# Two gathered tables: the order of their turns, and where the next turn's picks stand

## The chip, the cores and the metric

One core of one Trainium2 chip runs the whole program. The metric is the device time of one execution in microseconds, the median of several runs.

## The reference, cut to what matters

Two transformer blocks on 256 tokens of width 1024. Everything but the last layer, a product-key expert layer called `peer`, lies before the change. For each token and each of 8 heads it takes the 16 best of 128 x 128 experts, by the top 16 of two lists of 128 scores and then the top 16 of the 256 sums. Each picked expert has one row of 1024 numbers in a first table (u) and one in a second (v):

```python
v1, i1 = lax.top_k(s1, PEER_TOPK)
v2, i2 = lax.top_k(s2, PEER_TOPK)
cand = (v1[..., :, None] + v2[..., None, :]).reshape(PEER_CHUNK, PEER_HEADS, PEER_TOPK * PEER_TOPK)
best, pos = lax.top_k(cand, PEER_TOPK)
g = jax.nn.softmax(best, axis=-1)
a = jnp.einsum('chkd,cd->chk', u_tab[eidx], xc)
wgt = (jax.nn.gelu(a.astype(jnp.float32)) * g).astype(xc.dtype)
return jnp.einsum('chk,chkd->cd', wgt, v_tab[eidx])
```

So for 256 tokens 128 rows of u and 128 rows of v each are fetched: each u row is multiplied with its token (a dot), each v row is added to the token's output with its weight.

## The kernel before, in words

Tokens lie on the 128 partitions, in two halves t = 0, 1. The 128 picks of a half are cut into 4 groups of 32 picks (two heads), which makes 8 groups j = 0..7 (t = j // 4). One gather fetches the rows of one pick for the 128 tokens of a half: 128 rows of 4 KB, 512 KB. A **turn** is the 32 gathers of one table for one group; `TURNS` (L40) is the list of the 16 turns, and GpSimd issues all 512 gathers in this order (L1200 to L1215, the gather itself L1212). Before, the list runs u0, u1, v0, u2, v1, u3, ..., u7, v6, v7: the u rows are two groups ahead of the v rows.

Buffers: 29 row buffers of 128 x 1024 (`ROWBUFS`), plus a few places that are free only in the first turns. `ROW_ORDER` (L241) gives the places of the first 62 gathers by hand; after that a gather takes the buffer used longest ago, that of 29 gathers earlier. Before a gather into a used buffer, GpSimd waits for the reader of its old row (L1210): `dotted` for a u row, `summed` (TensorE) or `added` (VectorE) for a v row. Some buffers wait once for a bank of TensorE's query projections (`room_reader`). Before the first gather of a u turn GpSimd waits for `rowid_ready` (L1205), the row numbers of that group.

VectorE runs, for each group: `picks_of(j)` (L2241: top 16 lists, L2188 to L2193; the sums, L2203; the row numbers, up to L2233, and the shift for the softmax, L2250), `dots_of(j)` (L2263: one multiply-and-sum over 1024 numbers for each u row, L2274; a small copy, L2281, then says that they are ready), `weigh(j)` (L2283: waits for ScalarE's exp, L1500, and gelu, L1505, and makes the 32 weights), and `diagonals_made(j, q)` (L2257 to L2260: 8 diagonal matrices 128 x 128 in one instruction, four times a group). TensorE sums the v rows (`sum_rows`, L1040, matmuls L1058) with the diagonal as the stationary operand and two matmuls of 512 columns for a row; it waits for each row and for the diagonals. In group 6 the odd rows, and in group 7 all odd rows but the last, whose first half alone is also VectorE's, are added by VectorE instead (`on_vector`, L257, `add_rows`, L2294); for group 7 ScalarE makes the diagonals (L1515). Diagonals of group j may be written only when the sums of group j - 1 have read the old ones, those of group 0 only when the last scores are done (they lie in the queries' memory).

The order on VectorE is written out (L2342 to L2374). Before, `picks_of(1)` stands in the dots of group 0, `picks_of(2)` behind the dots of group 1, and from then on `picks_of(j + 2)` behind `weigh(j)`; the four diagonal blocks of group j - 1 are made between the dots of group j (`diagonal_blocks`, L278). The adds of groups 6 and 7 come last. `into_residual(t)` adds the finished half to the residual, `final_norm(t)` writes its output.

Of the kernel before, what the change touches and what calls it, by code (L numbers as in the profile page):

```python
# [36 lines left out]
PICKS = PH * PTOP  # L37
ROWBUFS = 29
GROUP = 32
TURNS = [("u", 0), ("u", 1), ("v", 0), ("u", 2), ("v", 1), ("u", 3), ("v", 2), ("u", 4), ("v", 3), ("u", 5), ("v", 4),  # L40
         ("u", 6), ("v", 5), ("u", 7), ("v", 6), ("v", 7)]
LAST = 7
MADE = 8
EPS = 1e-6
# [44 lines left out]
def build(nc, A, out):  # L89
    ctx = ExitStack()  # L90
    with ctx:
# [146 lines left out]
        rowbufs += [scratch[:, 1, :]]  # L238
        assert len(rowbufs) == ROWBUFS
        rowbufs += [scratch[:, 0, :], arena1[:, 2048:3072], arena1[:, 3072:4096], arena2[:, 2048:3072], arena2[:, 3072:4096]]  # L240
        ROW_ORDER = [*range(10), 32, 33, 30, 31, 10, 11, *range(8), 28, 29, 8, 9, *range(12, 20), 10, 11, *range(8), 28, 29, 8, 9, *range(20, 24), *range(12, 16), *range(24, 28)]  # L241
        g2row, flrow = arena1[:, 0:1024], arena1[:, 1024:2048]
        finaljunk = actT[:, :, :].rearrange("p c t -> p (c t)").rearrange("p (a d) -> p a d", d=D)
        diag = arena2[:, :].rearrange("p (i c) -> p i c", c=P)
# [8 lines left out]
        def row_place(table, j, i):  # L253
            b, use, before_ = row_of[TURNS.index((table, j)) * GROUP + i]
            return b, use
# [13 lines left out]
        def row_reader(n):  # L269
# [4 lines left out]
            if on_vector(j, i):  # L274
                return "added", adds_to(j, i)
            return "summed", sums_to(j, i)

        def diagonal_blocks(j):  # L278
            return (range(MADE - 1, GROUP, MADE) if j else range(13, 29, 4)) if j < LAST else ()

        def row_sem(b):

# [1287 lines left out]
        def _(dve):  # L1570
# [670 lines left out]
            def picks_of(j):  # L2241
                t, g = j // 4, j % 4
                best_of(t, (2 * g, 2 * g + 1), f"{g}")
                rows_of_table(t, (2 * g, 2 * g + 1))
                shift_of(j)
# [3 lines left out]
                b3 = best[:, t, 2 * g:2 * g + 2, :]  # L2249
                v(V.tensor_tensor(gates_of(j), b3, b3[:, :, 0:1].to_broadcast([P, 2, PTOP]), ALU.subtract), "best_shift")  # L2250

            def diagonals_made(j, q):

                t, i0 = j // 4, MADE * q
                k = GROUP * (j % 4) + i0
                if j:
                    dve.wait_ge(ev("summed"), sums_to(j - 1, i0 + MADE - 1))  # L2257
                elif q == 0:
                    full(dve, f"ks{NT - 1}3")
                V.tensor_tensor(diag[:, i0:i0 + MADE, :], rep_(ident[:, :], 1, [P, MADE, P]), rep_(gates[:, t, k:k + MADE], 2, [P, MADE, P]),  # L2260
                                ALU.mult).then_inc(ev("diag_ready"), 1)

            def dots_of(j, picks=range(GROUP)):  # L2263
# [6 lines left out]
                for i in picks:  # L2270
                    b, use = row_place("u", j, i)
                    k = GROUP * (j % 4) + i
                    dve.wait_ge(row_sem(b), row_count(b, use))
                    V.tensor_tensor_reduce(rowbufs[b], rowbufs[b], x, 1.0, 0.0, ALU.mult, ALU.add,  # L2274
                                           dots[:, t, k:k + 1]).then_inc(ev("dotted"), 1)
                    if j and i in diagonal_blocks(j - 1):
                        diagonals_made(j - 1, diagonal_blocks(j - 1).index(i))
                if picks[-1] < GROUP - 1:
                    return
                dve.wait_ge(ev("dotted"), GROUP * j + picks[-1] + 1)  # L2280
# [72 lines left out]
            pn_rows(1)  # L2353
            dots_of(0, range(5, 8))
            half_out("pn", 1, modsc[:, 2, :], mod[:, 24:32, 0])
            dots_of(0, range(8, 10))
            picks_of(1)
            dots_of(0, range(10, GROUP))
            weigh(0)
            for j in range(1, LAST + 1):  # L2360
                dots_of(j)
                if j == 1:
                    picks_of(2)
                if j == 5:
                    into_residual(0)
                if j == 7:
                    final_norm(0)
                weigh(j)
                if j + 2 <= LAST:
                    picks_of(j + 2)  # L2370
            add_rows(LAST - 1)
            add_rows(LAST)
            into_residual(1)
            final_norm(1)  # L2374

# [27 lines left out]
```

## Time and profile before

| | us |
|---|---|
| median of 3 runs (lowest, highest) | 1710.25 (1706.31, 1710.44) |
| the profiled execution, its own time | 1713.17 |
| its span | 1711.3 |
| gathers: first issue, last issue | 937.88, 1693.60 |

A timeline line gives start, duration, engine, line, instruction, its operands and the idle time of the engine before it, with what ended it. Short names: PE is TensorE, PEld its weight loads, DVE VectorE, ACT ScalarE, POOL GpSimd. "issue" means that the profile shows nothing that was waited for, "remote" another core or an unknown queue. Of the page, the parts that matter are these: the last 18 of the 40 slices (42.8 us each) are the gathers.

```profile
span 1711.3 us, 16826 instructions
PE 1435.8 (84%) x6088; PEld 798.8 (47%) x6088; DVE 952.1 (56%) x2069; ACT 244.9 (14%) x435; POOL 519.4 (30%) x541
...
PE   7999989999999999999999567927768576767566
...
DVE  4979753232323222555454687675858576663844
...
POOL 3000000000000000000000546576676767676773
...
DMA  9776959999999999844240987899999999999996
```

### The profile page before, as it was taken

The numbers are of one execution on the slowest core, as the hardware profiler recorded it, in microseconds if no ns is written. First come the engines' busy times: TensorE is split into PE (matmuls) and PEld (weight loads), VectorE is DVE, ScalarE is ACT, GpSimd is POOL, SyncE is SP. The second block draws the span as 40 slices with busy tenths as digits, with TensorE's granted clock in tenths as the row PEclk, the third lists the DMA queues.
The fourth block names the chain that finished last, engine by engine and source line by source line (L and its number), as shares of the span: only waits on it lengthen the run. The fifth ranks groups of instructions, "written<-read, shape, count | busy, mean of one in ns | idle before, by whom it ended". The sixth has DMA issues, their size and how long they took to land.

```text
span 1711.3 us, 16826 instructions
## 1 busy us (share of the span) xinstructions
PE 1435.8 (84%) x6088; PEld 798.8 (47%) x6088; DVE 952.1 (56%) x2069; ACT 244.9 (14%) x435; POOL 519.4 (30%) x541
## 2 busy tenths in 40 slices
PE   7999989999999999999999567927768576767566
PEld 6878454343434343488877465403323232222222
DVE  4979753232323222555454687675858576663844
ACT  3134241010100111301062001000000000010001
POOL 3000000000000000000000546576676767676773
PEclk9999999999999999999999788968878788888897
DMA  9776959999999999844240987899999999999996
GB/s 303 281 273 215 339 247 429 424 429 428 428 429 429 428 429 428 314 150 146 98 136 11 387 316 278 309 399 385 354 394 340 396 346 396 352 390 351 377 410 240
DMA packets 135350, 565.33 MB, mean 330 GB/s; under 512 B 11513, under 2 KB 17446, under 8 KB 122748
## 3 DMA queue, kind: packets, MB, share of 16 engines
q1 hardware_dynamic: 60668, 295.66, 43.4%
q0 software_dynamic: 74416, 268.84, 41.1%
q8 instruction: 32, 0.52, 0.1%
q14 instruction: 26, 0.21, 0.0%
q10 hardware_dynamic: 208, 0.09, 0.0%
HBM read 563.49 MB, written 1.06 MB: 330 GB/s over the span
## 4 chain that ended last, share of the span: by engine, by line
PE 56%; DVE 25%; issue 8%; POOL 4%; DMA 3%; another core or an unknown queue 2%; ACT 1%; SPq 0%; POOLq 0%; DVEq 0%; ACTq 0%
PE psum L426 47%; DVE ring L2274 8%; PE psum L1058 7%; POOL ring L1212 4%; DVE arena L1671 3%; DVE arena L1725 2%; DVE arena L2260 1%; DMA ring<-in_ada_w_dram 1%; DVE qT L2190 1%; DVE qT L2188 1%; DMA ring<-in_peer_v_dram,attnT 1%; DVE tok L2274 1%; DMA ring<-in_w_in_dram 1%; DVE kdup L2188 1%
## 5 line engine op out<-in xcount | busy, mean ns | idle before, releaser
L1058 PE MATMUL psum<-ring,arena 128*128 128x512 f32 x740 | 369.4, 647 | 181.4 <-DMA ring<-in_peer_v_dram,attnT 111.8
L426 PE MATMUL psum<-ring,arena 128*64 128x512 f32 (+1 forms) x1552 | 340.4, 594 | 1.4 <-DVE arena L1951 1.4
L1058 PEld LDWEIGHTS psum<-ring,arena 128*128 128x128 f32 x740 | 150.4, 206 | 396.4 <-issue 290.5
L1212 POOL DMA_INDIRECT dft<-in_peer_u_dram,attnT x11 | 11.7, 1060 | 926.4 <-DVE attnT L2233 922.7
L426 PE MATMUL psum<-actT,ring 128*128 128x256 f32 (+1 forms) x1424 | 266.1, 347 | 19.1 <-issue 15.3
L426 PEld LDWEIGHTS psum<-actT,ring 128*128 128x128 f32 x1424 | 236.4, 195 | 48.6 <-issue 23.9
L2274 DVE CUSTOM_DVE_ANT_0 ring<-ring,psum 128x1024 f32<-128x1024 f32 x203 | 236.8, 1216 | 22.2 <-issue 14.6
L1212 POOL DMA_INDIRECT ring<-in_peer_u_dram,attnT x203 | 199.5, 983 | 128.3 <-issue 58.3
L1212 POOL DMA_INDIRECT ring<-in_peer_v_dram,attnT x211 | 207.0, 981 | 68.9 <-issue 61.1
L426 PEld LDWEIGHTS psum<-ring,arena 128*64 128x64 f32 (+1 forms) x1552 | 109.1, 137 | 217.3 <-issue 203.8
L1993 DVE TENSOR_TENSOR arena<-arena,psum 128x512 f32<-128x512 f32 x16 | 16.9, 1059 | 203.9 <-PE psum L426 203.9
L1505 ACT ACT_TABLE_LOAD x8 | 10.3, 1283 | 508.0 <-issue 342.2
L426 PEld LDWEIGHTS psum<-arena,scratch 128*128 128x128 f32 x544 | 63.4, 192 | 13.0 <-issue 13.0
L426 PE MATMUL psum<-arena,scratch 128*128 128x128 f32 x544 | 67.8, 278 | 0.0
L426 PE MATMUL psum<-tok,arena 128*128 128x512 f32 x128 | 59.2, 605 | 0.0
L426 PE MATMUL psum<-ring,tok 128*128 128x512 f32 x128 | 55.8, 594 | 0.6 <-DVE tok L1806 0.6
L2017 DVE TENSOR_TENSOR resid<-resid,psum 128x512 f32<-128x512 f32 x64 | 44.1, 689 | 13.8 <-PE psum L426 13.8
L2011 DVE COPY tok<-psum 128x512 f32<-128x512 f32 x16 | 11.1, 692 | 72.9 <-PE psum L426 72.9
L2307 DVE SCALAR_TENSOR_TENSOR scratch<-ring,attnT,scratch 128x1024 f32<-128x1024 f32 x25 | 32.1, 1285 | 32.9 <-DMA ring<-in_peer_v_dram,attnT 31.6
L1671 DVE SCALAR_TENSOR_TENSOR arena<-arena,colsB 128x256 f32<-128x256 f32 x120 | 47.9, 480 | 0.1
L1058 PE MATMUL psum<-tok,arena 128*128 128x512 f32 x68 | 36.4, 666 | 9.6 <-issue 9.1
L1951 DVE TENSOR_TENSOR arena<-psum,xgain 128x1024 f32<-128x1024 f32 x17 | 20.8, 1225 | 37.0 <-PE psum L426 37.0
(423 smaller groups left out, 1446.7 us busy)
## 6 DMA issues: line engine op xcount, KB each, us to landing
ring<-in_w_gate_dram SPq DMA_DIRECT2D x32, 2048.0 KB, 11.9
ring<-in_w_up_dram SPq DMA_DIRECT2D x32, 2048.0 KB, 15.9
ring<-in_w_down_dram SPq DMA_DIRECT2D x32, 2048.0 KB, 14.9
ring<-in_w_in_dram SPq DMA_DIRECT2D x15, 2048.0 KB, 13.8
ring<-in_ada_w_dram SPq DMA_DIRECT2D x12, 2048.0 KB, 15.7
ring<-in_w_out_dram SPq DMA_DIRECT2D x4, 2048.0 KB, 7.9
ring<-in_peer_wq_dram SPq DMA_DIRECT2D x4, 2048.0 KB, 11.7
ring<-in_w_attn_out_dram SPq DMA_DIRECT2D x2, 2048.0 KB, 7.9
```

What stands on the lines that cost most here:

```text
L426: return nc.tensor.matmul(o, lhsT, rhs, start=(k == 0), stop=(k == n - 1))
L1058: last = nc.tensor.matmul(psum[:, 4 + 2 * t + n, :], diag[:, i, :], rowbufs[b][:, n * 512:(n + 1) * 512], start=j % 4 == 0 and i == 0, sto ...
L1212: pool.indirect_dma_start(out=rowbufs[b], out_offset=None, in_=tab, in_offset=bass.IndirectOffsetOnAxis(ap=rowid[:, j // 4, k:k + 1], axis ...
L1671: V.scalar_tensor_tensor(yT[:, c, :], vpad[:, c, j:j + T], w, yT[:, c, :], ALU.mult, ALU.add).then_inc(ev("tap"), 1)
L1725: v(V.scalar_tensor_tensor(acc, w, scT[:, k, 0:1], acc, ALU.mult, ALU.add), "ada_summed" if done else None)
L1951: V.tensor_tensor(xT, psum[:, 0:2, :].rearrange("p b (k c) -> p (b k) c", k=4), rep_(xgain[:, :], 2, [P, KD, BOTH]), ALU.mult).then_inc(ev ...
L2017: V.tensor_tensor(r, r, psum[:, MIX_BANK[n, t], :], ALU.add).then_inc(ev("mixed"), 1)
L2188: step(V.max(vals[:, 8 * r:8 * r + 8], src))
L2190: step(V.max_index(idx[:, 8 * r:8 * r + 8], vals[:, 8 * r:8 * r + 8], src))
L2260: V.tensor_tensor(diag[:, i0:i0 + MADE, :], rep_(ident[:, :], 1, [P, MADE, P]), rep_(gates[:, t, k:k + MADE], 2, [P, MADE, P]), ALU.mult). ...
L2274: V.tensor_tensor_reduce(rowbufs[b], rowbufs[b], x, 1.0, 0.0, ALU.mult, ALU.add, dots[:, t, k:k + 1]).then_inc(ev("dotted"), 1)
L2307: V.scalar_tensor_tensor(acc, rowbufs[b], w, acc, ALU.mult, ALU.add).then_inc(ev("added"), 1)
```

## The change

The list of turns becomes u0, v0, u1, v1, ..., u7, v7, so that the v rows of a group are gathered straight behind its u rows. The places of the first gathers written out by hand are adapted. On VectorE the picks of group j + 1 now stand behind the weights and the diagonals of group j; `picks_of(1)` moves from among the dots of group 0 to behind `weigh(0)`. The four diagonal blocks of a group are made in one go after its weights, no longer between the dots of the next group. The adds of group 6 stand behind the picks of group 7 instead of behind everything. The residual of the first half is made in group 4 instead of group 5. What is summed by which engine stays, and so does the number of gathers, dots, diagonals, sums and adds.

```diff
--- before.py
+++ after.py
@@ -37,8 +37,7 @@
 PICKS = PH * PTOP
 ROWBUFS = 29
 GROUP = 32
-TURNS = [("u", 0), ("u", 1), ("v", 0), ("u", 2), ("v", 1), ("u", 3), ("v", 2), ("u", 4), ("v", 3), ("u", 5), ("v", 4),
-         ("u", 6), ("v", 5), ("u", 7), ("v", 6), ("v", 7)]
+TURNS = [(table, j) for j in range(8) for table in "uv"]
 LAST = 7
 MADE = 8
 EPS = 1e-6
@@ -238,7 +237,7 @@
         rowbufs += [scratch[:, 1, :]]
         assert len(rowbufs) == ROWBUFS
         rowbufs += [scratch[:, 0, :], arena1[:, 2048:3072], arena1[:, 3072:4096], arena2[:, 2048:3072], arena2[:, 3072:4096]]
-        ROW_ORDER = [*range(10), 32, 33, 30, 31, 10, 11, *range(8), 28, 29, 8, 9, *range(12, 20), 10, 11, *range(8), 28, 29, 8, 9, *range(20, 24), *range(12, 16), *range(24, 28)]
+        ROW_ORDER = [*range(10), 32, 33, 30, 31, 10, 11, *range(8), 28, 29, 8, 9, 10, 11, *range(12, 16), *range(8), 28, 8, 9, *range(16, 20), 10, 11, 12, 13, *range(20, 28)]
         g2row, flrow = arena1[:, 0:1024], arena1[:, 1024:2048]
         finaljunk = actT[:, :, :].rearrange("p c t -> p (c t)").rearrange("p (a d) -> p a d", d=D)
         diag = arena2[:, :].rearrange("p (i c) -> p i c", c=P)
@@ -274,9 +273,6 @@
             if on_vector(j, i):
                 return "added", adds_to(j, i)
             return "summed", sums_to(j, i)
-
-        def diagonal_blocks(j):
-            return (range(MADE - 1, GROUP, MADE) if j else range(13, 29, 4)) if j < LAST else ()
 
         def row_sem(b):
 
@@ -2249,7 +2245,12 @@
                 b3 = best[:, t, 2 * g:2 * g + 2, :]
                 v(V.tensor_tensor(gates_of(j), b3, b3[:, :, 0:1].to_broadcast([P, 2, PTOP]), ALU.subtract), "best_shift")
 
-            def diagonals_made(j, q):
+            def diagonals_made(j):
+
+                for q in range(GROUP // MADE):
+                    diagonal_block(j, q)
+
+            def diagonal_block(j, q):
 
                 t, i0 = j // 4, MADE * q
                 k = GROUP * (j % 4) + i0
@@ -2273,8 +2274,6 @@
                     dve.wait_ge(row_sem(b), row_count(b, use))
                     V.tensor_tensor_reduce(rowbufs[b], rowbufs[b], x, 1.0, 0.0, ALU.mult, ALU.add,
                                            dots[:, t, k:k + 1]).then_inc(ev("dotted"), 1)
-                    if j and i in diagonal_blocks(j - 1):
-                        diagonals_made(j - 1, diagonal_blocks(j - 1).index(i))
                 if picks[-1] < GROUP - 1:
                     return
                 dve.wait_ge(ev("dotted"), GROUP * j + picks[-1] + 1)
@@ -2353,23 +2352,22 @@
             pn_rows(1)
             dots_of(0, range(5, 8))
             half_out("pn", 1, modsc[:, 2, :], mod[:, 24:32, 0])
-            dots_of(0, range(8, 10))
+            dots_of(0, range(8, GROUP))
+            weigh(0)
             picks_of(1)
-            dots_of(0, range(10, GROUP))
-            weigh(0)
+            diagonals_made(0)
+            add_rows(0)
             for j in range(1, LAST + 1):
                 dots_of(j)
-                if j == 1:
-                    picks_of(2)
-                if j == 5:
+                if j == 4:
                     into_residual(0)
                 if j == 7:
                     final_norm(0)
                 weigh(j)
-                if j + 2 <= LAST:
-                    picks_of(j + 2)
-            add_rows(LAST - 1)
-            add_rows(LAST)
+                if j < LAST:
+                    diagonals_made(j)
+                    picks_of(j + 1)
+                add_rows(j)
             into_residual(1)
             final_norm(1)
```

## Rows read from the trace of the kernel before

**Rows 1.** Windows: length, busy us of PE, PEld, DVE, ACT, POOL; clock, DMA share, GB/s.

```profile
1242.00:1283.00 41.00, 27.40 (x55) 11.56 (x56) 22.23 (x60) 3.02 (x4) 31.12 (x33) 0.79 1.01 396
1283.00:1333.00 50.00, 34.88 (x73) 14.46 (x72) 42.00 (x89) 0.00 (x0) 32.72 (x32) 0.81 0.92 339
...
1262.00:1287.00 25.00, 16.45 (x33) 6.17 (x31) 4.07 (x20) 0.00 (x0) 18.82 (x20) 0.81 1.03 409
```

**Rows 2.** Timeline of GpSimd (start, us, what, idle before it), 937 us to the end.

```profile
937.88 1.03 POOL L1212 DMA_INDIRECT dft<-in_peer_u_dram,attnT  x1 [922.73 <-DVE attnT L2233]
...
1045.99 0.95 POOL L1212 DMA_INDIRECT ring<-in_peer_u_dram,attnT  x1 [8.21 <-PE psum L426]
...
1107.32 0.94 POOL L1212 DMA_INDIRECT tok<-in_peer_u_dram,attnT  x1 [11.50 <-DVE attnT L2233]
...
1194.72 0.94 POOL L1212 DMA_INDIRECT ring<-in_peer_u_dram,attnT  x1 [0.30 <-issue]
...
1291.84 1.07 POOL L1212 DMA_INDIRECT ring<-in_peer_u_dram,attnT  x1 [5.23 <-issue]
...
1553.73 0.94 POOL L1212 DMA_INDIRECT dft<-in_peer_u_dram,attnT  x1 [0.30 <-issue]
...
1605.01 0.94 POOL L1212 DMA_INDIRECT ring<-in_peer_v_dram,attnT  x1 [0.30 <-DVE attnT L2274]
...
1673.26 0.94 POOL L1212 DMA_INDIRECT ring<-in_peer_v_dram,attnT  x1 [0.30 <-issue]
...
1693.60 0.94 POOL L1212 DMA_INDIRECT scratch<-in_peer_v_dram,attnT  x1 [0.30 <-issue]
```

**Rows 3.** Timeline of VectorE, a set of picks, free (1108 to 1123 us).

```profile
1108.18 0.49 DVE L2188 MAX8 qT<-arena 128x8 f32<-128x128 f32 x2
...
1113.07 0.76 DVE L2203 TENSOR_TENSOR spec<-qT 128x256 f32<-128x256 f32 x2
...
1122.47 0.18 DVE L2233 CAST attnT<-attnT 128x32 int32<-128x32 f32 x1
```

**Rows 4.** Timeline of VectorE, end of the dots of turn u3, then the set picked behind them.

```profile
1257.14 0.08 DVE L2274 DVE_READ_ACCUMULATOR2_ANT attnT<- 128x1 f32 x1
...
1260.35 0.49 DVE L2188 MAX8 qT<-arena 128x8 f32<-128x128 f32 x2
...
1291.68 0.76 DVE L2203 TENSOR_TENSOR spec<-qT 128x256 f32<-128x256 f32 x2 [3.91 <-remote]
...
1300.90 0.18 DVE L2233 CAST attnT<-attnT 128x32 int32<-128x32 f32 x1
```

**Rows 5.** Timeline of TensorE, the sums of v0 (first line) and v2.

```profile
1060.85 6.11 PE L1058 MATMUL psum<-ring,arena 128*128 128x512 f32 x8 [10.66 <-DMA ring<-in_peer_v_dram,attnT]
...
1252.61 21.21 PE L1058 MATMUL psum<-ring,arena 128*128 128x512 f32 x48
...
1280.39 1.01 PE L1058 MATMUL psum<-ring,arena 128*128 128x512 f32 x1 [1.79 <-issue]
```

**Rows 6.** Windows of VectorE's crawling and free dots; timeline of the end of the crawling ones.

```profile
1136.00:1186.00 50.00, 26.75 (x56) 11.36 (x57) 31.01 (x49) 0.00 (x0) 34.69 (x36) 0.75 1.00 388
1217.00:1257.00 40.00, 22.92 (x49) 9.74 (x48) 39.97 (x67) 0.00 (x0) 28.01 (x30) 0.79 0.97 371
...
1189.50 0.15 DVE L2281 COPY st<-epscol 128x1 f32<-128x1 f32 x1 [3.70 <-remote]
...
1195.79 0.19 DVE L2292 TENSOR_TENSOR attnT<-attnT 128x32 f32<-128x32 f32 x1 [1.21 <-DVE attnT L2289]
```

**Rows 7.** VectorE's weigh of turn 0; the chain that ended last (start, us, what).

```profile
1031.06 0.19 DVE L2292 TENSOR_TENSOR attnT<-attnT 128x32 f32<-128x32 f32 x1 [10.51 <-ACT attnT L1505]
...
1693.60 6.18 DMA scratch<-in_peer_v_dram,attnT
```

**Rows 8.** VectorE's adds, by line, from 980 us on.

```profile
L2307 DVE SCALAR_TENSOR_TENSOR scratch<-ring,attnT,scratch 128x1024 f32<-128x1024 f32 x25 | 32.1, 1285 | 32.9 <-DMA ring<-in_peer_v_dram,attnT 31.6 <-issue 1.3
```

## The prediction

> **What bounds the kernel now.** I read the slices of the page first. Up to about 937 us the program is untouched by the change. From there on GpSimd issues 512 gathers of 128 rows (512 KB each), 16 turns of 32, and the DMA line stays near full while no compute engine does. So I went to the windows by turn [rows 1]: in a turn of the second table (v2, 41 us) the DMA moves 396 GB/s, in a turn of the first (u4) 339 over 50 us instead of 40. Then GpSimd's own timeline [rows 2]. The gathers start at 937.88, and one follows another after 1.25 us as long as nothing is waited for. The reader should see where it waits: up to turn v0 on TensorE's query and score banks (five waits of 3 to 9 us, the last the 8.21 us before 1045.99), then 11.50 us for the row numbers of turn u2, and from u3 on a few waits of 1 to 5 us at the head of each u turn. u3 starts at 1194.72 and u7 at 1553.73: four pairs of turns in 359.0 us, so **89.8 us for a pair**, against 64 x 1.25 = 80.0 with no wait. In the long undisturbed run from 1605.01 to 1673.26 there are 54 gaps in 68.25 us, 1.264 us each, so the true floor of a pair is 80.9 us. The last gather is issued at 1693.60 and the span ends at 1711.3: a tail of 17.7 us.
>
> Who makes GpSimd wait? A gather into a used buffer waits until the row of 29 gathers earlier has been read. In a u turn that was a v row, so it waits on TensorE's sums. TensorE runs freely for 21 us in v2 and then falls to one matmul in 2.8 us [rows 5]. VectorE does the same at the same time, in the picks: a set of picks takes 14.9 us when undisturbed (1108.18 to 1123.08), but 41.0 us from 1260.35 to 1301.31 [rows 3, 4]; two more sets behind it, of the same pattern, took 45.8 and 46.1. I call this **the crawl**: each instruction comes 1.4 us or more after the last, for reasons the profile puts down to "issue" or "remote". It has two marks. It begins after GpSimd has issued for some 25 to 35 us without a pause, with the DMA at its ceiling (409 GB/s in the crawling stretch from 1262 to 1287 [rows 1]), and it ends some 5 us after GpSimd stops: the pause of 5.23 us begins at 1286.61, and VectorE runs freely from 1291.68 [rows 2, 4]. It hits dots too: 23 dots and 3 diagonals took 50 us from 1136 to 1186, 1.92 us each, while from 1217 to 1257 VectorE had 39.97 us of work in 40, 32 dots and 4 diagonals: 1.11 us each [rows 6].
>
> **Part 1, the order u0 v0 u1 v1 ...** The number of gathers, their sizes, the 29 buffers and the split between TensorE and VectorE stay. What changes is the price of lateness. Before, the row numbers of a turn were picked two turns ahead (only u2 was late, by 11.50 us). Now u(j+1) stands behind v(j), and its numbers are picked only after weigh(j), which needs the last dot of u(j). So GpSimd stands still at the head of each u turn until that chain is done, if it is longer than the 40 us of v(j). Behind the waiting gather on GpSimd's queue stand all later gathers; nobody else issues any.
>
> **Part 2, one pair of turns in the new order**, from the first gather of u(j) at 0:
> - GpSimd ends issuing v(j) at 64 x 1.25 = 80 (80.9 at 1.264).
> - The last u row is issued at about 39 and lands by 46 (the last gather of the program starts at 1693.60 and ends a wait of 6.18 us on its landing [rows 7]). Free dots keep up (1.14 against 1.25 us), so the dots end near 47.
> - From the last dot to the first pick: 1257.22 to 1260.35, 3.1 us [rows 4]. Four diagonal blocks follow now in one go, a pitch of 1.14 us, 4.6 us. Before, they lay between the dots. Picks can start at 55.
> - Picks in the crawl: the first part, up to L2203, took 31.3 us (1260.35 to 1291.68; in the two sets of the same pattern 28.4 and 34.5), against 4.9 us free; the second part, L2203 to the row numbers, takes 9.4 us when free [rows 3, 4]. From 55 the first part ends at 83 to 90, when GpSimd has stopped (80) and the engines are free again (86). The second part ends at 95.
> - If the dots crawl as well, from about 30 on: 13 of them at 1.92 us instead of 1.25 end at 55, weigh takes 6 to 10 us (1189.50 to 1195.98, after 3.70 us of waiting [rows 6]), the diagonals 8, the picks begin at 75, advance a few instructions by 86 and need some 12 more: 98.
> So the pair takes between 94 and 100; I take **97 us**, nearer the second case, since the pause of 14 to 17 us at the head of the turn is the only one and the crawl of [rows 6] began 29 us after such a pause (1107.32). That is 7.2 us worse than 89.8. TensorE is not late: its sums of v(j) start near 68 at the latest, run 20 picks or so by 86 and the rest by 97 at 0.87 us a pick (21.21 us for 24 picks [rows 5]), and u(j+1) asks only for the fourth of them first. What goes: the u turns' waits on v sums (about 8 us a pair), which this pause swallows.
>
> **Part 3, the start.** u0 is unchanged. Picks 1 no longer stand between the dots of turn 0, but the weights of turn 0 wait for ScalarE, which does the gelu just before 1031.06 behind the query and score copies; VectorE was idle 10.51 us there [rows 7]. So they are no earlier: 1031, and picks 1, 14.9 us when free [rows 3], take 1031 to 1046, in a stretch where GpSimd waits for banks anyway. The diagonals of turn 0 need the last score matmul and stay at 1051.64. v0.29 needs v0.0 summed, u1.0 needs v0.3: TensorE starts near 1053, and 8 matmuls take 6.11 us (its row at 1060.85 [rows 5]), so u1.0 goes at about 1059.5. The 97th gather is then issued at 1059.5 + 32 x 1.25 = 1099.5, against 1107.32: **a gain of 7.8 us**.
>
> **Part 4, the end.** u7.0 starts at 1059.5 + 6 x 97 = 1641.5. Odd rows of v6 are added by VectorE, now right after picks 7: 16 adds of 1.285 us [rows 8] run 20.6 us, and u7.0 waits for the second, 2.6 us. Then 63 gaps of 1.26 us: last issue at 1723.5, tail 17.7: 1741.2. The dots of turn 7 begin 20.6 us late and catch up 0.11 us each when free; the adds of v7 (15.5 x 1.285 = 20 us) then still fit beside its gather. If those dots crawl (22 x 1.92 = 42 us from about 1674), weigh comes at 1726, the adds end at 1747 instead of 1700.62 + 30 = 1731, up to 17 us more. Before, VectorE's adds did not crawl in this stretch but TensorE did, so I take 5 of the 17: **span 1746**. The residual of the first half (2.8 us) moves from turn 5 to turn 4 and the final norm stays: in a turn whose chain is the bound it costs its 2.8 us, inside the 94 to 100. The profiled execution took 1713.17 for a span of 1711.3, and the median of three is 1710.25, so span less 1.05: **1745 us**.
>
> **A rule against this.** By the Trainium skill, page "SBUF — State Buffer", section on who interferes with whom, a DMA never contends with a compute engine. By that rule the picks should take their free 14.9 us beside the gathers and the time would be that of the first rival. The crawling picks of 41 to 46 us [rows 4] don't bear it out here.
>
> **Rivals.**
> - *No crawl in the new order* (faster): the chain ends at 55 + 14.9 = 70, before GpSimd is through v(j), and a pair takes 80.9. Then 1059.5 + 485.4 + 2.6 + 79.4 + 17.7 = 1644.6, time 1643. For it: the floor is real and the chain is short when free. Against: all three sets picked behind 20 us of unbroken gathering crawled, and the new order breaks off less. 0.08.
> - *A mild crawl* (faster or level): it comes later or costs half, picks end at 84 to 91, a pair takes 85 to 92: from 1745 - 12 x 6 = 1673 to 1715. For it: the picks behind weigh 1 (1197 to 1217 us) crawled only for their first third, since GpSimd had short pauses there. 0.14.
> - *The end and the dots crawl in full* (slower still): pair 100 and 17 us at the end: 1745 + 18 + 12 = 1775. It decides once the crawl starts within 30 us of each restart. 0.14.
> - *The pause takes the crawl's place without changing the sum*: pair 90 to 93, where the break-even lies (1745 - 35 = 1710 at 91.2). 0.04 of the chance lies within 0.3%, which is about what a measurement of this kernel can tell.
> The forecast, pair 94 to 99, has 0.60 (1727 to 1757). Range 1698 to 1775: it leaves out the no-crawl case and half of the mild one. Faster 0.19, same 0.05, slower 0.76.
>
> **What would show it.** Right: from u2 on, one wait of 12 to 18 us for the row numbers (VectorE, L2233) ahead of each u turn, none in the u turns; pairs of 94 to 99 us; picks that take 20 to 45 us and run free only from 5 us after GpSimd stops; the 97th gather near 1100. Wrong: waits under 8 us at the turn heads or picks near 15 us (crawl misjudged), or GpSimd waiting on dots or sums inside the turns.

## The result and the profile after

The changed kernel takes 1742.37 us (median of ten runs, 1727.29 to 1746.18) against 1709.65 for the kernel before beside it (ten runs, 1706.31 to 1720.02): ratio 1.0166, 95% interval 1.0130 to 1.0201. It is slower, by 33 us; forecast were 1745 in total and 1746 for the span. The profiled execution took 1747.04 with a span of 1745.2, that of before 1713.17 and 1711.3: 33.9 us more span. The ten runs fall into two groups, three at 1727 to 1730 us and seven at 1740 to 1746; the profiled execution goes with the upper one, 4.7 us above the median. What parts the groups is not known.

First the page of the kernel after: its head, and of its costliest groups that of TensorE's sums out of the ring buffers (records, busy us, mean ns).

```profile
span 1745.2 us, 16826 instructions
...
L1054 PE MATMUL psum<-ring,arena 128*128 128x512 f32 x742 | 355.7, 632 | 226.0 <-issue 200.4
```

All lines of the page move by four: the gather is L1208 now (L1212 before), the sums are L1054, the row numbers L2229. GpSimd's timeline of the kernel after (start, us, what, idle before it) answers to [rows 2]. The first gathers of v1 and of the u turns stand here, one gather inside u1, one wait inside u4, the wait in v6 and the last gather:

```profile
1059.56 0.94 POOL L1208 DMA_INDIRECT idft<-in_peer_u_dram,attnT  x1 [1.28 <-PE psum L1054]
...
1079.66 0.94 POOL L1208 DMA_INDIRECT ring<-in_peer_u_dram,attnT  x1 [0.78 <-PE psum L1054]
...
1112.11 0.95 POOL L1208 DMA_INDIRECT ring<-in_peer_v_dram,attnT  x1 [0.30 <-issue]
...
1153.96 0.94 POOL L1208 DMA_INDIRECT ring<-in_peer_u_dram,attnT  x1 [0.30 <-issue]
...
1254.62 0.94 POOL L1208 DMA_INDIRECT ring<-in_peer_u_dram,attnT  x1 [11.42 <-DVE attnT L2229]
...
1350.07 0.95 POOL L1208 DMA_INDIRECT ring<-in_peer_u_dram,attnT  x1 [10.01 <-DVE attnT L2229]
...
1386.79 0.95 POOL L1208 DMA_INDIRECT tok<-in_peer_u_dram,attnT  x1 [4.58 <-remote]
...
1436.74 0.94 POOL L1208 DMA_INDIRECT ring<-in_peer_u_dram,attnT  x1 [0.30 <-issue]
...
1534.99 0.94 POOL L1208 DMA_INDIRECT ring<-in_peer_u_dram,attnT  x1 [8.89 <-DVE attnT L2229]
...
1628.28 1.87 POOL L1208 DMA_INDIRECT ring<-in_peer_v_dram,attnT  x1 [9.93 <-DVE scratch L2304]
...
1631.77 1.02 POOL L1208 DMA_INDIRECT scratch<-in_peer_u_dram,attnT  x1 [0.30 <-issue]
...
1714.11 1.77 POOL L1208 DMA_INDIRECT ring<-in_peer_v_dram,attnT  x1 [0.30 <-issue]
```

The reader should see three things. (1) The new wait is there: 11.42, 10.01 and 8.89 us for the row numbers ahead of u3, u4 and u6, but none ahead of u2 and u5. (2) Waits stay inside the u turns. In u1 they are TensorE's: nearly all through it a gather goes every 1.72 us instead of 1.25, each 0.78 us behind the sum that it waits for. From u2 on they are not. u2 to u6 hold 4.6 to 8.9 us each (4.58 above), but the row whose place the gather takes had then been summed 5 to 25 us before. The gather at 1386.79 takes the place of the thirtieth row of v3, and TensorE was through with all of v3 at 1374.7 (its rows stand below). So GpSimd stands still there with nothing outstanding that the profile shows, whatever engine a line names. I call this **GpSimd's own stall**. The kernel before has the same in u3 to u7: its 5.23 us ahead of 1291.84 [rows 2] are for the seventh row of v2, summed at 1263.5. (3) From u1 (1059.56) to u7 (1631.77) six pairs take 572.2 us, **95.4 a pair** (94.4, 100.7, 95.5, 86.7, 98.3, 96.8), against 89.8 before. The last gather goes at 1714.11, 20.5 us later than before, and the tail behind it is 31.1 us instead of 17.7: 20.5 + 13.4 = 33.9, the whole difference.

VectorE's timeline of the kernel after: first and last instruction of picks 3 and their L2203 of before (L2199 now), then picks 5, then what follows the last dot of turn 7.

```profile
1214.74 0.48 DVE L2184 MAX8 qT<-arena 128x8 f32<-128x128 f32 x2
...
1232.85 0.76 DVE L2199 TENSOR_TENSOR spec<-qT 128x256 f32<-128x256 f32 x2 [5.30 <-remote]
...
1254.17 0.18 DVE L2229 CAST attnT<-attnT 128x32 int32<-128x32 f32 x1
...
1408.93 0.48 DVE L2184 MAX8 qT<-arena 128x8 f32<-128x128 f32 x2
...
1413.81 0.76 DVE L2199 TENSOR_TENSOR spec<-qT 128x256 f32<-128x256 f32 x2
...
1423.35 0.18 DVE L2229 CAST attnT<-attnT 128x32 int32<-128x32 f32 x1
...
1684.39 0.08 DVE L2275 DVE_READ_ACCUMULATOR2_ANT attnT<- 128x1 f32 x1
...
1694.19 0.15 DVE L2280 COPY st<-epscol 128x1 f32<-128x1 f32 x1 [9.72 <-issue]
...
1704.68 0.19 DVE L2291 TENSOR_TENSOR attnT<-attnT 128x32 f32<-128x32 f32 x1 [1.21 <-DVE attnT L2288]
```

Picks 3 take 39.8 us, picks 5 only 14.8. Picks 2 took 25.1, 4 38.4, 6 37.6 and 7 35.1, all beside gathers without a pause. Picks 5 began 22 us after the 4.58 us stall that ended at 1386.79, and the turn behind them, u5, is one of the two that don't wait for row numbers. The last three rows are in no term of the forecast in this form: the last dot is done at 1684.47, but the weights of turn 7 only at 1704.87, 20.4 us later.

TensorE's timeline of the kernel after: sums of v0, the last of v3 and the first of v4, and those of v7 from its weights on.

```profile
1058.62 10.46 PE L1054 MATMUL psum<-ring,arena 128*128 128x512 f32 x24
...
1371.11 3.60 PE L1054 MATMUL psum<-ring,arena 128*128 128x512 f32 x8
1405.76 15.07 PE L1054 MATMUL psum<-ring,arena 128*128 128x512 f32 x28 [31.05 <-issue]
...
1706.68 6.21 PE L1054 MATMUL psum<-ring,arena 128*128 128x512 f32 x8 [69.72 <-issue]
```

24 records in 10.46 us are 0.43 us each. A pick is two matmuls of 512 columns (the two halves of the row) and leaves **four** such records: the trace has 898 for the 225 picks that TensorE sums (the last one with one matmul alone), 742 of them in the page's row above, and the gathers of u1, each let go by one summed pick, come 1.72 us apart. So a pick costs 1.72 us and a turn of 32 picks 55 us, where the forecast took 0.87 us a pick from [rows 5].

Windows of the kernel after, columns as in [rows 1]: u2, v2, u3, v3, then the stretches of crawling picks 3 and of free picks 5.

```profile
1153.96:1201.81 47.85, 31.29 (x60) 12.69 (x60) 33.17 (x55) 0.00 (x0) 30.16 (x32) 0.76 0.92 349
1201.81:1254.62 52.81, 36.12 (x70) 15.19 (x71) 27.31 (x83) 1.51 (x2) 31.95 (x32) 0.76 0.89 349
1254.62:1298.73 44.11, 25.14 (x59) 10.83 (x57) 33.96 (x55) 1.51 (x2) 30.16 (x32) 0.85 0.97 370
1298.73:1350.07 51.34, 35.23 (x71) 14.84 (x72) 26.29 (x83) 1.51 (x2) 31.89 (x33) 0.80 0.90 357
1215.00:1243.00 28.00, 24.21 (x53) 10.01 (x51) 8.51 (x42) 0.00 (x0) 21.30 (x23) 0.93 1.01 393
1409.00:1424.00 15.00, 15.00 (x33) 6.52 (x32) 14.34 (x65) 0.17 (x1) 11.59 (x12) 0.92 0.96 360
```

Before, the v turn was the quick one (41 us, 396 GB/s) and the u turn slow; now both stay at 349 to 370 GB/s, the v turns shown at 51 to 53 us since they hold the wait that ends with the next u turn's first gather. In the crawling stretch VectorE has 8.51 us of work in 28, in the free one 14.34 in 15.

### The profile page after: what moved, and what is told of

Read it like the earlier page. It is cut to its first block, busy times and chain, and to the rows that moved or that the text cites. A ratio compares the mean times of both kernels' runs of the same rounds, so it can differ in the third digit from the quotient of the medians.

```text
span 1745.2 us, 16826 instructions
## 1 busy us (share of the span) xinstructions
PE 1421.0 (81%) x6088; PEld 798.4 (46%) x6088; DVE 964.6 (55%) x2069; ACT 243.2 (14%) x435; POOL 516.1 (30%) x541
## 4 chain that ended last, share of the span: by engine, by line
PE 65%; issue 12%; DVE 11%; POOL 5%; DMA 3%; another core or an unknown queue 1%; ACT 1%; SPq 0%; DVEq 0%; ACTq 0%
PE psum L422 46%; PE psum L1054 17%; POOL ring L1208 4%; DVE arena L1667 3%; DVE arena L1721 2%; DMA ring<-in_peer_v_dram,attnT 1%; DMA ring<-in_ada_w_dram 1%; DVE arena L2261 1%; DMA ring<-in_w_in_dram 1%; PE psum L905 0%; PE psum L775 0%; PE psum L781 0%; DMA ring<-in_peer_u_dram,attnT 0%; DMA idft<-in_peer_u_dram,attnT 0%
## 5 line engine op out<-in xcount | busy, mean ns | idle before, releaser
L1054 PE MATMUL psum<-ring,arena 128*128 128x512 f32 x742 | 355.7, 632 | 226.0 <-issue 200.4
L1054 PEld LDWEIGHTS psum<-ring,arena 128*128 128x128 f32 x742 | 148.4, 202 | 429.8 <-issue 418.2
L2275 DVE CUSTOM_DVE_ANT_0 ring<-ring,psum 128x1024 f32<-128x1024 f32 x203 | 245.2, 1220 | 86.5 <-DMA ring<-in_peer_u_dram,attnT 57.3
L1208 POOL DMA_INDIRECT dft<-in_peer_u_dram,attnT x9 | 8.6, 960 | 930.2 <-DVE attnT L2229 927.3
L1208 POOL DMA_INDIRECT ring<-in_peer_v_dram,attnT x212 | 215.9, 1018 | 96.9 <-issue 60.1
L1208 POOL DMA_INDIRECT ring<-in_peer_u_dram,attnT x203 | 192.6, 949 | 121.4 <-issue 49.7
L422 PE MATMUL psum<-tok,arena 128*128 128x512 f32 x128 | 59.2, 605 | 0.0
L1054 PE MATMUL psum<-tok,arena 128*128 128x512 f32 x60 | 30.3, 647 | 29.6 <-issue 29.6
```

The source lines that it names most:

```text
L422: return nc.tensor.matmul(o, lhsT, rhs, start=(k == 0), stop=(k == n - 1))
L1054: last = nc.tensor.matmul(psum[:, 4 + 2 * t + n, :], diag[:, i, :], rowbufs[b][:, n * 512:(n + 1) * 512], start=j % 4 == 0 and i == 0, sto ...
L1208: pool.indirect_dma_start(out=rowbufs[b], out_offset=None, in_=tab, in_offset=bass.IndirectOffsetOnAxis(ap=rowid[:, j // 4, k:k + 1], axis ...
```

## The experiments

Two theories stood after that. **Crawl**: the chain last dot, weights, diagonals, crawling picks sets the pair. **Ring**: TensorE's 55 us of sums in a ring with weights, buffers, rows and dots sets it. Nine of the eleven kernels are the changed kernel with one edit (in one of them with two), two (said there) are the kernel before with one. Each was profiled in one execution. Before's medians beside them were 1711.23, 1711.78 and 1710.8 us.

### 1 and 2. A pause of GpSimd, placed where it frees the picks, and where it does not

```diff
+ if table == "v" and j >= 1 and i == 0:     # second kernel: table == "u" and j >= 1 and i == 16
+     pb, puse, _ = row_of[turn * GROUP - 1] # second kernel: row_of[turn * GROUP + 15]
+     pool.wait_ge(row_sem(pb), row_count(pb, puse))
```

> The changed kernel, with one wait more on GpSimd: before the first gather of each turn v1 to v7 it waits until the last row of the u turn ahead has landed. Crawl theory (VectorE and TensorE slow down after some 30 us of unbroken gathering and recover when the gathers have drained): this costs a pause of about 6 us a pair, but the crawl's clock starts anew at the head of v, so the picks run free (about 15 us instead of 35 to 40), the waits of 9 to 11 us for the row numbers vanish, and a pair of turns takes 86 to 88 us instead of 95.4: 1680 to 1700 us. Rival (the picks are slow for a reason of their own, such as their code or their own semaphores, whatever the gathers do): the pause comes on top, picks stay at 35 to 40 us, the time is 1760 to 1780.

> The same pause in the middle of each u turn from u1 on (before row 16, until row 15 has landed). It takes the same share of the gathers' time, but leaves about 20 us of u and then 40 us of v unbroken behind it. Crawl theory: the crawl begins some 30 us after the pause, so about at row 8 of v, before or with the picks, which stay slow (30 to 40 us); nothing is gained in the pairs, or up to 3 us a pair, and the time lies between 1725 and 1765. Rival (any pause helps since it lowers the mean load of the DMA): the same gain as with the pause at the head of v, 1680 to 1700.

Measured: the pause at the head of v gives 1748.86 us (1744.97 to 1750.21), ratio to the kernel before 1.0206 [1.0164, 1.0248]; the pause in the middle of u 1780.01 (1776.49 to 1782.03), 1.0397 [1.0355, 1.0438]. The picks did what was said: behind the pause at v every set takes 14.6 to 14.8 us and no u turn waits for row numbers; behind the pause in u they take 37 to 41.5 and u waits 9.6 to 14.4. But the time of the first did not fall. The first kernel's timeline of GpSimd, head of v2, head of u3 and a wait inside u3:

```profile
1211.40 0.94 POOL L1211 DMA_INDIRECT ring<-in_peer_v_dram,attnT  x1 [5.96 <-DVE attnT L2278]
...
1252.57 0.94 POOL L1211 DMA_INDIRECT ring<-in_peer_u_dram,attnT  x1 [0.30 <-issue]
...
1268.03 0.94 POOL L1211 DMA_INDIRECT ring<-in_peer_u_dram,attnT  x1 [5.80 <-remote]
```

Its timeline of TensorE, the sums of v2 (only the third of some ten single records stands here):

```profile
1229.59 18.19 PE L1054 MATMUL psum<-ring,arena 128*128 128x512 f32 x42
...
1253.76 1.01 PE L1054 MATMUL psum<-ring,arena 128*128 128x512 f32 x1 [2.21 <-issue]
...
1271.76 10.46 PE L1054 MATMUL psum<-ring,arena 128*128 128x512 f32 x24
```

Its window over the picks behind that pause:

```profile
1218.00:1233.00 15.00, 15.00 (x34) 6.41 (x33) 14.62 (x64) 0.00 (x0) 11.34 (x13) 0.96 1.00 377
```

The crawl is not gone, it comes later: from 1248 to 1267 TensorE runs one record in 2.1 to 2.8 us. Meanwhile GpSimd stalls for 5.80 us ahead of 1268.03; the sum that this gather waits for, of the twelfth row of v2, was done at 1238.3, so this is its own stall and no wait for TensorE. Such stalls make 47 us in u2 to u6 together, where the changed kernel has 32. The pauses at v1 to v6 make 39 us and stand in the place of 40 us of waits at the turn heads and in v6. The pairs come out at 95.0 to 99.3, 97.2 in the mean against 95.4. Sum: no gain, although the tail is only 18.0 us. Free picks beside a DMA share of 1.00 and 377 GB/s also show that a full queue alone does not make the crawl. The expectation of 1680 to 1700 fell, since it left no stall in the rest of the pair. The second kernel confirms the other half: a pause that frees nothing costs its own 6 us a pair, 1780 - 1742 = 38.

### 3. Picks ahead of the dots

```diff
 for j in range(1, LAST + 1):
+    if j < LAST:
+        picks_of(j + 1)
     dots_of(j)
...
         diagonals_made(j)
-        picks_of(j + 1)
```

> The changed kernel with the picks of turn j+1 ahead of the dots of turn j (for j = 1 to 6) instead of behind its weights and diagonals; the order of the turns stays u0 v0 u1 v1. Theory of the prediction (the loss sits in the chain dots, weights, diagonals, picks that GpSimd waits for): the waits for row numbers vanish, a pair takes 83 to 90 us, limited by TensorE's sums, and the time is 1690 to 1715. Rival (the order of the turns itself is the loss, since sums and v rows come too close): GpSimd then waits for sums instead, a pair stays at 93 to 97 and the time at 1730 to 1745.

Measured: 1717.02 us (1715.07 to 1735.81), 1.0039 [1.0010, 1.0068]. Five pairs take 90.2, 89.7, 92.5, 88.9 and 98.0. Its timeline of GpSimd, the head of u3 and what follows:

```profile
1241.11 0.94 POOL L1208 DMA_INDIRECT ring<-in_peer_u_dram,attnT  x1 [0.30 <-issue]
...
1247.17 0.94 POOL L1208 DMA_INDIRECT tok<-in_peer_u_dram,attnT  x1 [3.83 <-remote]
```

No u turn waits for row numbers although the picks crawl for 42 to 45 us in five of the six sets; what is left are 9 to 12 us of GpSimd's own stalls in each of u2 to u6 (the sums waited for were done 4 to 28 us before), as before the change. So of the 1742.4 - 1709.7 = 33 us about 25 go with the place of the picks (1742.4 - 1717.0), and about 6 are left for the rest of the change, the order of the turns and the diagonals in one go among it (1717.0 - 1711.2). By the two profiled spans (1745.2 and 1715.5), 19.6 us of the gain lie in the six pairs, 2.0 in the start and 8.2 in the tail (22.9 instead of 31.1 us). The tail does not hang on that chain; it depends on whether the weights of turn 7 crawl.

### 4 to 6. Fewer gathers in flight

```diff
+ n_ = turn * GROUP + i
+ if n_ >= 96:
+     pb, puse, _ = row_of[n_ - 4]   # 4; in the two others 5
+     pool.wait_ge(row_sem(pb), row_count(pb, puse))
```

> The changed kernel, where GpSimd from the 97th gather on issues a gather only when the one four before it has landed, so that at most four of 512 KB are under way. This tells a full DMA queue from a busy DMA. If the crawl comes from the queue that builds up behind 1.25 us issues (backlog), it doesn't occur: picks take 15 us and a pair 81 to 86 us, or, if four are too few to keep the rate, the gathers slow to 1.4 to 1.6 us and a pair takes 90 to 102. If it comes from the DMA moving 410 GB/s, whatever the queue: picks still take 35 us and the time is 1740 or more.

> As the depth of four, with five gathers under way. At four a gather took 1.64 us (1164.06 to 1272.56 for 64 and their waits) and neither VectorE's picks nor TensorE's sums crawled. Five should take about 1.64 x 4 / 5 = 1.31 us each, 84 us for a pair, at about 400 GB/s. Queue theory (the crawl comes from a queue that builds up behind issues at 1.25 us): still no crawl, picks 15 us, a pair 84 to 90, time 1660 to 1700. Rate theory (the crawl comes with the DMA moving close to 410 GB/s): crawl as in the changed kernel, picks 30 to 40 us, time 1735 to 1770.

The same with five in flight on the kernel before:

> The kernel before with the same bound of five gathers under way from the 97th on. Its pair of turns takes 89.8 us, of which about 8 are waits for TensorE's sums behind the crawl. Queue theory: no crawl, a pair 84 to 86 us, time 1680 to 1695. Rate theory: the crawl stays and the bound only adds its slower issue, time 1715 to 1745.

Measured: four in flight 1817.31 us (1815.68 to 1822.44), 1.0615 [1.0570, 1.0661]; five 1747.23 (1740.68 to 1759.28), 1.0190 [1.0152, 1.0229]; five on the kernel before 1723.14 (1717.06 to 1729.37), 1.0059 [1.0036, 1.0082]. Windows of the kernel with four in flight, a whole pair and then its picks:

```profile
1164.06:1272.56 108.50, 60.00 (x137) 26.33 (x136) 58.87 (x137) 3.02 (x4) 62.13 (x64) 0.78 0.91 321
1228.00:1243.00 15.00, 15.00 (x35) 6.67 (x34) 14.59 (x65) 0.00 (x0) 10.17 (x10) 0.96 0.88 292
```

The kernel with five in flight, a window over crawling picks:

```profile
1320.00:1335.00 15.00, 15.00 (x37) 6.64 (x36) 2.03 (x10) 0.00 (x0) 10.31 (x12) 1.00 0.97 376
```

With four in flight nothing crawls anywhere: all six sets of picks take 14.5 to 14.8 us and TensorE sums a turn in 55 to 56 us on end. But a gather goes only every 1.63 to 1.7 us, and that rate alone makes the pair of 108.5. With five, VectorE has 2.03 us of work in 15 at 376 GB/s: neither a deeper queue nor the full 409 GB/s of [rows 1] is needed for the crawl. Some sets escape it (14.8, 18.7), most do not (31 to 40), and on the kernel before the sets are mixed too (14.6 to 45.7). A bound of five hardly bounds: a gather lands some 6 us after its issue (6.18 us for the last of the kernel before [rows 7]), so at one in 1.25 us about five are in flight anyway (an estimate). The crawl goes away, then, where fewer gathers are in flight and they come more slowly. The two fell together, and no run parts them. Removing it this way costs more than it returns.

### 7 and 8. Half of TensorE's sums

```diff
+ if n == 1 and j < LAST and 0 < i < GROUP - 1 and not on_vector(j, 1):
+     continue       # alone, and in another kernel on top of the pause at v
```

For groups 0 to 5 the second half of the output columns lacks most of its sum in these two kernels.

> The changed kernel with the pause at the head of v (picks free at 15 us there, yet a pair still took 95 to 98 us), and with TensorE's second matmul of a pick left out for groups 0 to 5 but for the first and last pick, so that half of the output's columns lack most of their sum. Theory now: behind the picks a second ring bounds the pair, weights of u(j), 32 sums of 1.72 us (four records of 0.43, not two), the buffers that they free, the rows of u(j+1), their dots, the weights again: 69.5 us and the crawl of TensorE. With half the matmuls the ring is 42 us and the crawl, so it no longer bounds, and a pair falls to the gathers and the pause, 86 to 89 us: 1690 to 1705. Rival (something else keeps the pair at 96, the pauses themselves or the dots): 1740 or more.

> The changed kernel without the pause, and with the same half of TensorE's matmuls left out for groups 0 to 5 (those output columns lack most of their sum). If the chain over the picks alone bounds the pair, as the prediction had it, the pair stays at 95 to 98 us from u2 on, and only the head of u1, where gathers went at 1.72 us with the sums, gets some 12 us shorter: 1725 to 1740. If TensorE's ring is what bounds, the pair falls to 85 to 88 and the time to 1675 to 1695.

Measured: with the pause 1735.08 us (1733.81 to 1737.23), 1.0134 [1.0100, 1.0168]; without it 1775.72 (1775.14 to 1781.19), 1.0379 [1.0341, 1.0417]. Both expectations fell, and the second run is the most telling of the study: with nearly half of TensorE's matmuls of groups 0 to 5 gone the kernel is 33 us slower than the changed one. Its timeline of GpSimd, first gather of v2 and of u3, and of VectorE, the first instruction behind the last dot of turn 3:

```profile
1194.53 0.94 POOL L1210 DMA_INDIRECT ring<-in_peer_v_dram,attnT  x1 [0.31 <-issue]
...
1255.07 0.94 POOL L1210 DMA_INDIRECT ring<-in_peer_u_dram,attnT  x1 [19.83 <-DVE attnT L2231]
...
1312.39 0.15 DVE L2282 COPY st<-epscol 128x1 f32<-128x1 f32 x1 [8.53 <-remote]
```

Its window over the picks between them:

```profile
1217.00:1235.00 18.00, 18.00 (x43) 7.98 (x42) 3.01 (x16) 0.00 (x0) 13.73 (x15) 1.00 1.03 409
```

From u2 on a u turn goes through in 40 us, 1194.53 - 1154.72, and GpSimd has no stall in it. So gathering stays unbroken, VectorE crawls in picks at 409 GB/s until GpSimd stops, and u2 to u6 wait 12.1 to 21.2 us each for their row numbers; the pairs are 97.0 to 102.8, 100.4 in the mean. The 97th gather is at 1101.38. That is the kernel that the forecast had described: sums never late, one wait at each turn's head. The picks are no slower than before (32 to 42 us). What is new is that VectorE crawls ahead of them: from the last dot to the weights turns 2 to 6 take 5.5 to 15.7 us (8.53 us of the 15.7 are the wait in the row above), where the changed kernel takes 2.1, and 4.0 in turn 4 with the residual. GpSimd's stalls in the u turns of the changed kernel cost time, then, but they break the run of gathers, and where they are gone the crawl reaches the weights and costs more. Run 5 has the same: 13.0, 17.7 and 6.2 us from the last dot to the weights in turns 3 to 5, and 13 to 17 us of waits ahead of u4 to u6. Why fewer matmuls end these stalls here is not known. In the other kernel, with the pause, they stay: 5.5 to 8.6 us in each of u2 to u7, with the sums waited for done 29 to 36 us before, and pairs of 91.9 to 96.2, 94.7 in the mean against 97.2. TensorE's amount of work was worth 2.5 us a pair in the first kernel, no more.

### 9. The pause at v7 alone

```diff
+ if table == "v" and j == LAST and i == 0:     # the same wait as above
```

> The changed kernel with one pause only, at the head of v7 (GpSimd waits until the last row of u7 has landed). In the changed kernel the last dot ended at 1684.5, but the weights came only at 1704.9, since VectorE crawled; TensorE's 17 sums of 1.72 us then ended at 1737, long after the last row, and the tail behind the last gather was 31 us instead of 17.7. If the crawl makes the tail, the pause costs 6 us of gathering and gives back 13 us of tail: 5 to 9 us faster than the changed kernel, 1733 to 1738. If the tail is only the work of turn 7 that now comes last, the pause comes on top: 1746 to 1750.

Measured: 1734.80 us (1732.40 to 1745.66), 1.0150 [1.0121, 1.0178], as expected. VectorE's timeline at the end of its turn 7:

```profile
1676.84 0.08 DVE L2278 DVE_READ_ACCUMULATOR2_ANT attnT<- 128x1 f32 x1
...
1679.56 0.19 DVE L2294 TENSOR_TENSOR attnT<-attnT 128x32 f32<-128x32 f32 x1
```

From the last dot to the weights it takes 2.8 us instead of 20.4, the adds of v7 keep up with their rows, and the tail behind the last gather (1712.30) is 18.0 us in a span of 1730.3. So 13 of the 33.9 us of span were weights of turn 7 that crawled. Less the pause of some 6 us, 7.6 us of the median are gained on the changed kernel. But the ratios of the two to the kernel before, 1.0150 and 1.0166, have intervals that overlap: the trace shows the shorter tail, the times leave the gain open.

Up to v7 this is the changed kernel profiled a second time. Its six pairs take 99.0, 85.7, 99.3, 94.3, 88.4 and 101.1 us, in sum 567.9 against 572.2, but one by one up to 15 us away from the first profile's. Here picks 3 ran nearly free (17.6 us), while picks 5, which did in the first profile, took 35, although GpSimd had stalled for 4.45 us 24 us ahead of them (4.58 and 22 there). The sum of the pairs repeats to 4 us, then; which set of picks escapes does not.

### 10. The same pause in the kernel before

> The kernel before with a pause at the head of the turns v1 to v6. Its picks lie 18 to 20 us behind the head of a v turn, so they should run free (15 instead of 41 to 46 us), which alone gives nothing there, since the row numbers are not late. What can be gained is what TensorE's crawl costs at the head of the u turns, about 8 us a pair, against 6 us of pause. Crawl and ring theory: about even, a pair 87 to 92 us, time 1700 to 1725. If the pause took the place of no other wait: 1709 + 6 x 6 = 1745.

Measured: 1738.39 us (1733.16 to 1743.85), 1.0152 [1.0127, 1.0177]. The picks run free (14.7 to 14.8 us in four sets of five; the fifth began 13 us behind its pause, further back than any set in run 1, and took 44; the three others behind a pause began after 4 to 6 us, not after 18 to 20 as expected), where the kernel before had them crawling for 41 to 46, and still a pair takes 95.1 instead of 89.8: the pause comes nearly in full on top. In the old order the crawl of the picks costs nothing, since the row numbers have a whole pair to spare; what costs there are GpSimd's own stalls in the u turns, and they stay (5.7 and 2.8 us in u3, with the sums waited for done 29 and 8 us before).

### 11. Diagonals behind the picks

```diff
-    diagonals_made(j)
     picks_of(j + 1)
+    diagonals_made(j)
```

> The changed kernel with the picks of turn j+1 ahead of the diagonals of turn j. The picks start 4.6 us earlier, and TensorE's sums start later by the length of the picks. If the chain over the picks is all that bounds the pair, it gets up to 4 us a pair faster: 1718 to 1740. If TensorE's ring (weights, 32 sums of 1.72 us, the buffers freed, rows, dots, weights) lies just below it, the sums become the bound at once: dots to dots 69.5 us and the picks of 15 to 35 us between, 95 to 110 us a pair, time 1740 to 1830.

Measured: 1823.86 us (1816.82 to 1846.39), 1.0638 [1.0607, 1.0670]; the profiled execution, 1846.39 us, is the longest of the four, so its pairs may be some 4 us longer than in the others. Its timeline of GpSimd:

```profile
1221.22 0.94 POOL L1208 DMA_INDIRECT ring<-in_peer_v_dram,attnT  x1 [0.30 <-DVE attnT L2275]
...
1272.98 0.94 POOL L1208 DMA_INDIRECT ring<-in_peer_v_dram,attnT  x1 [15.82 <-PE psum L1054]
...
1279.81 0.94 POOL L1208 DMA_INDIRECT ring<-in_peer_u_dram,attnT  x1 [1.28 <-PE psum L1054]
```

GpSimd now waits 15.82 us for sums at the thirtieth row of v2, and the pairs take 108.9 to 111.2. This is a true wait: it ends right behind the sum that the gather waits for, and the next u turn then goes at 1.72 us a gather. TensorE's ring is a second bound of its own: with a set of picks of 37 us put inside it, it makes the pair of 110. Without them it would be some 73 us (an estimate, 110 less 37), well under the 95.4 of the changed kernel, where it shows in u1 alone.

## Why the prediction was right, point by point

The time, the sign and the likeliest case's 1727 to 1757 held. **The mechanism** of parts 1 and 2, weights, diagonals and crawling picks between v(j) and u(j+1), is shown by run 3, which takes the picks out of that chain and brings back 25 of the 33 us, 20 of them in the pairs, and by run 8, in which that chain stands alone at 97.0 to 102.8 us a pair. The rule of the Trainium skill that was weighed (page "SBUF — State Buffer", section on who interferes with whom: a DMA never contends with a compute engine) is not borne out here either: picks take 14.8 us with four gathers in flight, and 35 to 40 in four of the six sets of the changed kernel.

**The pair**: 97 predicted, 95.4 measured. Over six pairs that is 572 instead of 582 us. The diagonals in one go cost 4.63 us as against 4.6, and picks 3 took 39.8 where the working gave 23 to 40. The shape was off: "one wait of 12 to 18 us" at each u turn came as 0 to 11.4 us, beside stalls of 4.6 to 8.9 us inside the turns that the forecast had at none. That the two add up to nearly the forecast's pair is in part luck: one by one the pairs lie between 85.7 and 101.1 in two profiles.

**Two steps failed.** The first is a size in part 2: "TensorE is not late: 0.87 us a pick (21.21 us for 24 picks [rows 5])". The 48 records of that row are 12 picks at 1.72 us, not 24 at 0.87. It hits part 3, the start. "u1.0 goes at about 1059.5" was right (1059.56), with luck: the eight records of [rows 5] that were taken for four picks are two. "The 97th gather at 1099.5, a gain of 7.8 us" was not: u1's gathers leave at the sums' 1.72 us and the 97th goes at 1112.11, 12.6 late and 4.8 behind before. The later first gather (942.42 against 937.88, in work ahead of the turns, and seen in some executions of the experiments and not in others) hardly reaches here: in run 1 it went at 937.72, and u1.0 only 1.6 us earlier. With halved sums (run 8) the 97th went at 1101.38. From u2 on TensorE was in fact not late, even at 1.72 us a pick: every sum that a stalled gather waited for was done at least 5 us before.

The second is a reading. The forecast took the waits in the u turns for waits on v sums, "about 8 us a pair, which this pause swallows". They are GpSimd's own stalls, before the change as after it, and the new waits at the turn heads did not swallow them. Neither a pause at v (run 1) nor that pause with halved sums (run 7) removes them; halved sums alone (run 8) do. What makes GpSimd stall stays open.

**The end.** "u7.0 waits for the second add, 2.6 us" was real but stood two gathers earlier and was larger: the last gathers of v6 wait 9.93 us for its first add (1628.28), which VectorE reaches only after picks 7, crawling, at 1627.22. u7.0 came at 1631.77 instead of 1641.5. The tail was taken as 17.7 + 5 = 22.7 and is 31.1, since the crawl met not the dots (free to 1684.47) but the weights behind them, 20.4 us; run 9 gives them 2.8 and the tail 18.0. Between u7.0 and the last gather 82.3 us were as good as forecast (2.6 + 79.4), but the working behind it miscounts: from 1605.01 to 1673.26 there are 52 gaps, not 54, so 1.31 us each with three longer ones among them, and the floor of a pair that a rival rests on is 82 to 84 us rather than 80.9.

The total was right because the misses cancel: last gather 1714.11 instead of 1723.5 (-9.4), tail 31.1 instead of 22.7 (+8.4). The rival without a crawl (80.9 a pair) was had in these runs only with the gathers slowed, and then the pair is 104.3 to 108.5.

What stays open is what the crawl is, and whether GpSimd's stalls are the same thing. The runs show when they come and go, not which resource the engines wait for.

## What to carry to other kernels

Where one queue issues all gathers, price a new order by the chain that each later gather waits on, with that chain's slowest durations beside a full DMA, and look at how much slack the old order gave it. Before dividing a row's time by its count, find out how many records one instruction leaves, for example from the pitch at which its consumers go. Before putting a wait down to the engine that the profile names, look up when that engine finished the very row that is waited for: here it had mostly been done for 4 to 30 us. A short wait that looks like pure loss can be what keeps a worse one away; only moving it alone tells, as does halving the work of an engine that seems late.

## What the runs showed of the hardware that was not expected

- Beside gathers issued every 1.25 to 1.33 us without a break, VectorE and TensorE fall to one instruction in 1.4 to 2.8 us, first some 15 to 50 us after the last pause. Five gathers in flight (376 to 394 GB/s) are enough; with four (321 GB/s, one in 1.63 to 1.7 us) it appears nowhere. A pause of 5 to 6 us ends it and moves the next onset back: in runs 1 and 7 it kept the crawl off every set of picks, all of which began 5 to 9 us behind it.
- GpSimd itself stands still for 1 to 7 us, one to three times in a u turn (4.58 us ahead of 1386.79), with the row to be replaced summed 4 to 36 us before and nothing else outstanding. With four gathers in flight only a short stall is left, some 2 us beyond the landing that the gather waits for, and it comes at every 85th gather (ahead of 1184.06, 1326.80, 1466.82, 1606.30 and 1747.50).
- Less work made the kernel slower: nearly half of TensorE's matmuls of groups 0 to 5 gone, 1775.7 instead of 1742.4 us.
- An f32 matmul of 512 columns leaves two records of 0.43 us each, with a loaded weight apiece.
